# Folding the sample chunk of a state-space group into the prompt schedule of a hybrid decoder layer

## The diff under test

The sample unit and the first prompt unit of the next group have their P, C and Z pieces in the four steps of k=4 together (in front of the loop for the first group). The sample chunk becomes the first of five steps of a joint unit, which carry the pieces of k=2 and the N and O of the last prompt unit and of the sample unit of the group before. N comes after three P instead of one, and O ahead of C. The sample unit's convolved features get a place of their own, in the first part of the tile `ofm`; the convolution's diagonals are built in two steps instead of one; the output weights of a group are requested one step later.

```diff
+    fm_s = ofm.rearrange("p a b -> p (a b)")[:, 0:320].rearrange("p (a b) -> p a b", a=5)
...
     def slots(u):
         g, k = UNITS[u]
-        v = u - 1 if k != 1 else u - 6
-        P, C, Z = [[(n, u + 1, i) for i in range(m)] if u < 19 else [] for n, m in (("P", 5), ("C", 5), ("Z", 3))]
-        N, O = [[(n, v, i) for i in range(m)] if v >= 0 else [] for n, m in (("N", 1), ("O", 8))]
+        nxt = u + 1 if k < 4 else u + 2
+        P, C, Z = pieces("P", nxt), pieces("C", nxt), pieces("Z", nxt)
         if k == 1:
-            return [P[:1] + N + P[1:3], P[3:4] + O + P[4:5], C, Z]
-        return [P[:1] + N + P[1:3],
-                P[3:4] + O[0:1] + P[4:5] + O[1:4],
-                C[:2] + O[4:5] + C[2:4] + O[5:6] + C[4:],
-                Z[:1] + O[6:7] + Z[1:2] + O[7:8] + Z[2:]]
+            N, O, Ns, Os = pieces("N", u - 2), pieces("O", u - 2), pieces("N", u - 6), pieces("O", u - 6)
+            return [P[:2], P[2:4] + N, P[4:] + Ns + O[:6], O[6:] + Os + C[:4], C[4:] + Z]
+        N, O = pieces("N", u - 1), pieces("O", u - 1)
+        Ps, Cs, Zs = [pieces(n, u + 1) if k == 4 else [] for n in "PCZ"]
+        return [Ps + P[:3] + N, P[3:4] + O[0:1] + P[4:5] + O[1:4], O[4:] + Cs + C[:4], C[4:] + Zs + Z]
+
+    def steps(g):
+        s = slots(5 * g + 1)
+        out = [(5 * g, 0, 17 * g, 0, 64, s[0])]
+        for k in range(1, 5):
+            us = s[1:] if k == 1 else slots(5 * g + k)
+            out += [(5 * g + k, k, 17 * g + 4 * k - 3 + c, c, 128, us[c]) for c in range(4)]
+        return out
+
+    def fmb(u):
+        g, k = UNITS[u]
+        return fm_s if k == 0 else fm[(k - 1) % 2]
 
-    FRONT0 = [("P", 0, cc) for cc in range(5)] + [("C", 0, cc) for cc in range(5)] + [("Z", 0, j) for j in range(3)]
+    FRONT0 = [p for n in "PCZ" for u in (0, 1) for p in pieces(n, u)]
...
-                if k == 1 and c == 2 and g:
+                if k == 1 and c == 3 and g:
                     pool.wait_ge(sem("oj"), 8 * TPOS[5 * g - 5] + 8)
                     pool.dma_start(out=wout, in_=woutssd_d[g].rearrange("(j p) d -> p j d", p=128)).then_inc(sem("w_out"), 16)
                 if k == 3 and g < 3:
-                    for i in ((), (0, 1, 2), (), (3, 4))[c]:
+                    for i in ((), (0, 1, 2), (3, 4), ())[c]:
                         load_w(g + 1, i)
...
-                if k == 4 and c == 0 and g < 3:
-                    ssd_consts_dve(g + 1)
-                for p in us[0 if k == 0 else c]:
+                if k == 4 and c < 2 and g < 3:
+                    ssd_consts_dve(g + 1, c)
+                for p in pc:
                     ssd_tail_dve(p)
```

More of the change, by code:

```diff
@@ L423, in tok @@
         return (TP, 64) if k == 0 else ((k - 1) * 512, 512)
-    def unit_chunks(u):
-        g, k = UNITS[u]
-        return [(17 * g, 0, 64)] if k == 0 else [(17 * g + 4 * k - 3 + c, c, 128) for c in range(4)]
     def acol(K):
@@ L435, in build, with pieces @@
     TPOS = {u: i for i, u in enumerate(TORDER)}
+    PIECES = {"P": 5, "C": 5, "Z": 3, "N": 1, "O": 8}
+    def pieces(n, u):
+        return [(n, u, i) for i in range(PIECES[n])] if 0 <= u < 20 else []
     def slots(u):
         g, k = UNITS[u]
-        v = u - 1 if k != 1 else u - 6
-        P, C, Z = [[(n, u + 1, i) for i in range(m)] if u < 19 else [] for n, m in (("P", 5), ("C", 5), ("Z", 3))]
-        N, O = [[(n, v, i) for i in range(m)] if v >= 0 else [] for n, m in (("N", 1), ("O", 8))]
+        nxt = u + 1 if k < 4 else u + 2
+        P, C, Z = pieces("P", nxt), pieces("C", nxt), pieces("Z", nxt)
@@ L443, in slots @@
         if k == 1:
-            return [P[:1] + N + P[1:3], P[3:4] + O + P[4:5], C, Z]
-        return [P[:1] + N + P[1:3],
-                P[3:4] + O[0:1] + P[4:5] + O[1:4],
-                C[:2] + O[4:5] + C[2:4] + O[5:6] + C[4:],
-                Z[:1] + O[6:7] + Z[1:2] + O[7:8] + Z[2:]]
-    FRONT0 = [("P", 0, cc) for cc in range(5)] + [("C", 0, cc) for cc in range(5)] + [("Z", 0, j) for j in range(3)]
-    TAIL = [(n, v, i) for v in (19, 15) for n, m in (("N", 1), ("O", 8)) for i in range(m)]
@@ L452, in build @@
-    ORDER = FRONT0 + [p for u in range(20) for s in slots(u) for p in s] + TAIL
+            N, O, Ns, Os = pieces("N", u - 2), pieces("O", u - 2), pieces("N", u - 6), pieces("O", u - 6)
[3 more added lines that the diff above has]
+        return [Ps + P[:3] + N, P[3:4] + O[0:1] + P[4:5] + O[1:4], O[4:] + Cs + C[:4], C[4:] + Zs + Z]
@@ new lines, in steps @@
+    def steps(g):
[9 more added lines that the diff above has]
+    FRONT0 = [p for n in "PCZ" for u in (0, 1) for p in pieces(n, u)]
+    TAIL = [p for v in (19, 15) for n in "NO" for p in pieces(n, v)]
@@ L453, in build @@
+    ORDER = FRONT0 + [p for g in range(4) for s in steps(g) for p in s[5]] + TAIL
     BANK = {p: i for i, p in enumerate(ORDER)}
-    PIECES = {"P": 5, "C": 5, "Z": 3, "N": 1, "O": 8}
     USED = {"P": "xraw", "C": "fm", "Z": "sz", "N": "rstd", "O": "sx"}
@@ L458, in number @@
         return PIECES[p[0]] * (TPOS[p[1]] if p[0] in "NO" else p[1]) + p[2]
[L460 to L464, removed]
     def half(K):
@@ L488, in ssd_sp @@
             load_hs(0, b)
[L489 to L499, removed]
+        for g in range(4):
+            sp.wait_ge(sem("cvo"), 10 * g + 5)
+            sp.dma_start(out=convs_d[:, g], in_=conv0s).then_inc(sem("st_convs"), 16)
+            if g < 3:
+                sp.wait_ge(sem("st_convs"), 16 * g + 16)
+                sp.dma_start(out=conv0s, in_=conv0_d[:, g + 1]).then_inc(sem("c_conv0"), 16)
+            for b in range(16):
                 store_hs(g, b)
@@ L502, in ssd_sp @@
                     load_hs(*divmod(16 * g + b + 3, 16))
[L503 to L507, removed]
+            sp.wait_ge(sem("cvo"), 10 * g + 10)
+            sp.dma_start(out=convp_d[:, g], in_=convo).then_inc(sem("st_convp"), 16)
+            sp.wait_ge(sem("hT"), 16 * (g + 1))
+            sp.dma_start(out=ssdp_d[g], in_=hT).then_inc(sem("st_ssdp"), 16)
         for name in ("st_convp", "st_ssdp", "st_convs"):
@@ L563, in ssd_pool @@
         ssd_mask_pool(1)
[L564 to L572, removed]
+        pool.wait_ge(sem("pp"), 10)
+        pool.dma_start(out=wout, in_=woutssd_d[0].rearrange("(j p) d -> p j d", p=128)).then_inc(sem("w_out"), 16)
+        for g in range(4):
+            for u, k, K, c, T, _ in steps(g):
+                if k == 0:
+                    ssd_mask_pool(K + 2)
+                    continue
                 b = K - 17 * g - 1
@@ L604, in ssd_pool @@
                         load_w(g + 1, i)
-            if k == 4:
-                pool.wait_ge(sem("gates"), g + 1)
-                pool.tensor_tensor(out=sqs, in0=ysamp[g % 2], in1=ysamp[g % 2], op=ALU.mult).then_inc(sem("sqs"), 1)
+            pool.wait_ge(sem("gates"), g + 1)
+            pool.tensor_tensor(out=sqs, in0=ysamp[g % 2], in1=ysamp[g % 2], op=ALU.mult).then_inc(sem("sqs"), 1)
     def ssd_pre_pe():
@@ L692, in ssd_pe @@
         ssd_pre_pe()
[L693 to L698, removed]
+        for g in range(4):
+            for u, k, K, c, T, pc in steps(g):
+                F = fmb(u)
                 c0 = 128 * c
@@ L711, in ssd_pe @@
                 tr.then_inc(sem("tr"), 1)
+                for p in pc[:1]:
+                    ssd_piece(p)
                 b = K - 17 * g - 2
-                ps_ = us[0 if k == 0 else c]
-                ssd_piece(ps_[0])
                 if b >= 0:
                     ssd_sample_state_pe(g, b)
-                for p in ps_[1:]:
+                for p in pc[1:]:
                     ssd_piece(p)
                 ssd_late_pe(u, g, k, K, c, T)
[L720 to L724, removed]
+            ssd_sample_state_pe(g, 15)
         for p in TAIL:
@@ L742, in ssd_late_pe @@
         Y = ps[6 + K % 2]
-        tx, M, Cs, F = Tx, dec[K % 2], eA[K % 3], fm[u % 2]
+        tx, M, Cs, F = Tx, dec[K % 2], eA[K % 3], fmb(u)
         if K >= 2:
@@ L846, in ssd_piece_act @@
             act.wait_ge(sem("cj"), 5 * u + i + 1)
[L847 to L850, removed]
+            if k == 0 and g and i == 0:
+                act.wait_ge(sem("oj"), 8 * TPOS[u - 2] + 8)
+            if k and 4 * g + k >= 3 and i == 0:
+                before = 17 * g + 4 * (k - 2) if k > 2 else 17 * g - 9 + 4 * k
+                act.wait_ge(sem("y"), before + 1)
+                act.wait_ge(sem("tr"), before + 1)
+            act.activation(out=fmb(u)[:, i, :n], in_=bank[:, :n], func=AF.Silu, bias=cwb[:, g, i, 4:5], scale=1.0).then_inc(sem("fm"), 1)
         elif kind == "Z":
@@ L894, in ssd_act @@
                 act.activation(out=Tx[:T], in_=ps[3].bitcast(BF16)[:T, 0:512], func=AF.Copy).then_inc(sem("tx"), 1)
-                ahead = c + 1 < len(cl)
-                if ahead:
+                if c < 3:
                     ssd_exp_ahead(K)
-                for p in us[0] + us[1] if k == 0 else us[c]:
+                for p in pc:
                     ssd_piece_act(p)
-                if not ahead:
+                if c == 3:
```

(26 more changed lines are left out.)

## The program it belongs to

```
x += 0.5 * swiglu(rms(x))
h = rms(x);  u, z, xBC, dt = split(h @ w_in)
S5 part : diagonal complex state, scan, GLU
SSD part: 24 heads x 64 in 4 groups, state 128, chunks of 128
  xBC = silu(causal_conv4(xBC) + bias);   x, B, C = split(xBC)
  acum = cumsum(dt * a) within the chunk
  y    = (C B^T * exp(acum_l - acum_s), causal) @ (dt x)  +  exp(acum) * (C @ state)
  state = exp(acum_end) * state + B^T @ (exp(acum_end - acum) * dt x)
  y    = (y + D x) * silu(z);   o = y * rsqrt(mean_group(y^2) + eps) * w
x += concat(o_s5, o_ssd) @ w_out
x += 0.5 * swiglu(rms(x));  y = rms(x)
```

## Where the time went without the edit

| | us |
|---|---|
| median of the timed runs | 2271.64 |
| profiled execution | 2277.18 |
| its span | 2275.0 |
| TensorE busy | 1778.2 (78%) |
| VectorE busy | 1088.2 (48%) |
| ScalarE busy | 723.6 (32%) |
| GpSimd busy | 487.0 (21%) |
| SSD chunk steps, about | 630 to 1460 |

### Profiler output for the unedited kernel

The page is one execution under the profiler, slowest core; times in us unless marked ns, Lnnn a source line. Parts: engine busy times, 40 slices in busy tenths (PEclk is TensorE's granted clock), DMA queues, the critical chain, the costliest instruction groups (busy, mean ns, idle before and its releaser), DMA issues.

```text
span 2275.0 us, 33560 instructions; the slowest of 8 cores (2242.5 to 2275.0 us)
## 1 busy us (share of the span) xinstructions
PE 1778.2 (78%) x10654; PEld 836.8 (37%) x10654; DVE 1088.2 (48%) x1964; ACT 723.6 (32%) x1520; POOL 487.0 (21%) x543
## 2 busy tenths in 40 slices
PE   2999999998477687868868776531457999999997
PEld 0344444443333343333334333211222444444443
DVE  1433233336135654674565456358978433233346
ACT  3211111134266445544554644120224211111134
POOL 1000000000035435652563445300621000000000
PEclk9999999998688788979888888665568999999998
DMA  9604112000464634553654464315223705011003
GB/s 224 95 1 66 19 16 41 1 1 1 66 84 71 100 64 79 85 87 57 95 88 81 58 69 63 58 42 58 43 55 51 116 1 74 11 25 32 1 16 138
DMA packets 107067, 132.78 MB, mean 58 GB/s; under 512 B 15468, under 2 KB 88940, under 8 KB 105836
## 3 DMA queue, kind: packets, MB, share of 16 engines
q0 software_dynamic: 31104, 48.81, 14.3%
q10 hardware_dynamic: 26656, 24.97, 11.8%
q1 hardware_dynamic: 49140, 56.86, 9.7%
HBM read 151.22 MB, written 27.61 MB: 79 GB/s over the span
## 4 chain that ended last, share of the span: by engine, by line
PE 66%; DVE 9%; ACT 7%; DMA 6%; issue 6%; POOL 2%; POOLq 1%; SPq 1%; ACTq 1%; DVEq 0%
PE ps L374 14%; PE ps L350 14%; PE ps L357 14%; PE ps L664 8%; PE ps L688 4%; PE ps L673 3%; ACT arena L812 3%; DMA arena<-a_scr 2%; PE ps L289 2%; DMA x<-xT 2%; DMA ssds<-arena 1%; PE ps L1099 1%; PE ps L1318 1%; PE ps L760 1%; ACT L812 1%
## 5 line engine op out<-in xcount | busy, mean ns | idle before, releaser
L405 DVE TENSOR_TENSOR arena<-ps,arena 128x512 bf16<-128x512 f32 (+1 forms) x220 | 131.5, 598 | 484.1 <-PE ps L357 462.0
L350 PE MATMUL ps<-h,arena 128*128 128x512 bf16 (+1 forms) x1760 | 353.4, 344 | 5.3 <-ACT arena L386 3.0
L386 ACT ACTIVATE arena<-ps 128x512 f32<-128x512 f32 (+1 forms) x220 | 114.9, 522 | 753.5 <-PE ps L350 752.4
L357 PE MATMUL ps<-h,arena 128*128 128x512 bf16 (+1 forms) x1760 | 352.3, 343 | 0.5 <-DVE arena L405 0.5
L374 PE MATMUL ps<-arena 128*128 128x512 bf16 (+1 forms) x1760 | 329.5, 342 | 6.7 <-ACT arena L271 3.9
L664 PE MATMUL ps<-h,arena 128*128 128x512 bf16 (+1 forms) x1280 | 284.5, 375 | 54.7 <-ACT arena L844 24.6
L413 DVE SCALAR_TENSOR_TENSOR x<-ps,x 128x512 f32<-128x512 f32 (+1 forms) x320 | 188.9, 597 | 144.0 <-PE ps L374 143.1
L374 PEld LDWEIGHTS ps<-arena 128*128 128x128 bf16 x1760 | 152.1, 98 | 179.6 <-issue 20.9
L350 PEld LDWEIGHTS ps<-h,arena 128*128 128x128 bf16 x1760 | 151.7, 98 | 174.0 <-issue 9.2
L357 PEld LDWEIGHTS ps<-h,arena 128*128 128x128 bf16 x1760 | 151.7, 98 | 169.2 <-issue 4.8
L664 PEld LDWEIGHTS ps<-h,arena 128*128 128x128 bf16 x1280 | 119.2, 108 | 193.0 <-issue 102.5
(11 more groups left out here) (243 smaller groups left out, 2035.0 us busy)
## 6 DMA issues: line engine op xcount, KB each, us to landing
arena<-a_scr ACTq DMA_DIRECT2D x31, 768.0 KB, 13.3
arena<-ssd SPq DMA_DIRECT2D x64, 192.0 KB, 3.5
ssds<-arena SPq DMA_DIRECT2D x64, 192.0 KB, 4.8
arena<-ffn_wg POOLq DMA_DIRECT2D x12, 768.0 KB, 22.7
arena<-ffn_wu POOLq DMA_DIRECT2D x12, 768.0 KB, 31.5
arena<-ffn_wd POOLq DMA_DIRECT2D x6, 1536.0 KB, 43.9
x<-xT SPq DMA_DIRECT2D x8, 1056.0 KB, 22.6
arena<-w_ssd POOLq DMA_DIRECT2D x32, 256.0 KB, 7.5
```

The lines of the kernel that those rows point to most:

```text
L350: mm = pe.matmul(pg[:, :w], wg_s[b][:, kc, fc * 128:(fc + 1) * 128], h[:, kc, t0:t0 + w], start=(kc == 0), stop=(kc == 7))
L357: mm = pe.matmul(pu[:, :w], wu_s[b][:, kc, fc * 128:(fc + 1) * 128], h[:, kc, t0:t0 + w], start=(kc == 0), stop=(kc == 7))
L386: act.activation(out=sg[n % 2][:, :w], in_=ps[n % 2][:, :w], func=AF.Silu).then_inc(sem("sgd"), 1)
L405: dve.tensor_tensor(out=actb[T % 2][:, fc, :w], in0=ps[2 + n % 2][:, :w], in1=sg[n % 2][:, :w], op=ALU.mult).then_inc(sem("prod"), 1)
```

## On the chip

Faster: a run takes 1.0% less time than it did.

The ratio of the time after to the time before is 0.990, with a 95% interval of 0.987 to 0.993: about 23 us of 2272 us, where 87 were forecast. The profiled execution after has a span of 2259.4 us on its slowest core, against 2275.0.

What follows compares the result with a forecast made beforehand. The prediction held the kernel bound, where the change acts, by uneven filling of its chunk steps, not by one engine. Its sum: 2272 - 75 - 16 - 6 + 10 = 2185 us, range 2150 to 2222 us.

Steps and rivals of the forecast that it cites:

- one pool of 69 us of full-clock TensorE work: Last unit, sample chunk and first prompt unit together: 117.4 us before, 69 us of it TensorE busy time weighted by clock.
- The assumed share: At group boundaries: the third prompt unit's share, 0.78, turns 69 us of work into 88 us; 92 taken.
- That term, forecast at 75 us: Work spread over nine steps at each of three group boundaries: 25 us less at each, 75 us.
- The forecast's strongest way to no gain: Last unit: TensorE waits behind ScalarE's evictions through three banks while weights stall groups; about 2250 us; within 2% 0.12.
- Its other half, a stall of 18 us per group on the output weights: Start of each new group: the output weight transfer stalls it by its full 18 us.
- where 10 were allowed for: Output weights requested a step later, taking 18.0 us to land: 10 us counted back against the gain.
- The smaller terms: Outside the boundary term: 16 us for the norm's move in otherwise unchanged units, about 6 us in the first group.
- Moving the norm behind three projections: Otherwise unchanged units: covers part of TensorE's 56.2 us wait for GpSimd's squares; 16 us gained.
- The first group's term: First group: projections move ahead of a 12.7 us wait, worth about 6 us.

## Afterwards

### Why the prediction was wrong

The main cause. The change moves the 13 long pieces (projections, convolutions, gates) of the first prompt unit out of the sample step into the last unit of the group ahead, and the sample step falls from 28.4 us to 4.4; sample chunk and first prompt unit together went from 73 us to 48 to 59 in each of three groups, a gain of 63 us. But the last unit, which now holds these pieces for two units, went from 44 to 60.6 us, 49 us lost in three groups. The net gain at the boundaries is 14 us, and the whole kernel is 1.0% faster (ratio 0.990, 0.987 to 0.993).

The step that failed. The forecast took the last unit, the sample chunk and the first prompt unit as one pool of 69 us of full-clock TensorE work and assumed that it would run at the share of an ordinary unit (the third of a group), 0.78, in about 92 us. It ran in 109.5 and 108.1 us at two boundaries and 120.1 at the first, a share near 0.6, the same as before (69 of 117). The size of the pool was right: after the change, too, busy time times clock is 44.69 x 0.80 + 4.40 x 1.00 + 34.91 x 0.83 = 69 us. At 0.78 the last unit's 35.8 us of it would take 46 us and the other 33.4 us 43; they took 60.6 and 48 to 59 us. That term, forecast at 75 us, measured 14. The assumed share was the step that failed: the forecast did not ask in which order the other engines meet the pieces.

What the last unit's 16 us are. About 9 of them came back in two experiments. With the five sample projections put behind the norm instead of ahead of the prompt's, the last unit fell by 5.6 us and the kernel went from a ratio of 0.990 to 0.982: in front, they fill the three rotating banks, TensorE stands for 4.3 us until ScalarE gets to evictions, and the norm starts 17.2 us into its step, 10.1 after the edit. Before the change TensorE had such a stall too (6.14 us), but no prompt projections stood behind it. With the convolution diagonals of the later groups left out, the last unit fell by 3.7 us on average and the ratio to 0.982 as well: eight of them ran for 4.64 us on VectorE ahead of the additions that free TensorE's banks. That run takes the work away, which the layer needs; that it would cost nothing behind the additions is not shown. With both, and a separate tile for the sample chunk's decay rows, which by itself does nothing for this unit, it took 51.9 us, and the ratio was 0.970. The common point, read from the order of the rows, is an engine that works its list in order. The Trainium skill, "PSUM — Partial Sum Buffer", section "Engine vs sequencer instructions", says that the queues of ScalarE, VectorE and GpSimd are strictly first in, first out. The trace agrees: the additions started at 1012.94 us, as the last diagonal was ending. The other 10 us over an ordinary unit's 42 are left with all three edits; the trace puts 4.6 of them into the step with the sample convolutions (16.1 us, 11.5 in an ordinary unit), under 3 into the one with the sample gates (10.7, 8.0) and 3 into the first step (16.1, 13.1). No run took these apart. By its steps the last unit grew by 1.7, 6.8, 5.7 and 2.0 us (before: 17.0, 8.6, 10.3 and 8.5); the edits took 2.6 us off the first and 6.3 off the second, and none off the third and fourth. Part of the rest is more work: the unit's 35.8 us of full-clock TensorE work are 4 more than an ordinary unit's 31.8, which at a share of 0.78 would be 5 us, an estimate.

With all three edits the kernel took 2201 us, 44 less than the 2245 estimated for the change alone; the forecast had missed by 64.

The forecast's strongest way to no gain had the first of these causes, the sample pieces in front: ScalarE evicting sample and prompt pieces through three banks. It was priced at 2250 us and a change within 2% was given a chance of 0.12; the time is 0.990 x 2272 = 2249 us. That the price fits is partly luck, since VectorE's diagonals and the transfers had a part in it that the forecast did not name. Its other half, a stall of 18 us per group on the output weights, did not happen: they landed in 11.4 us and cost 3.6 us in all, where 10 were allowed for.

A term that was missing. The 28 us sample step had covered transfers. Without it, ScalarE waited 17.1 us at the three boundaries, where it had not waited before, for the 768 KB of decay rows, requested only when the sample chunk frees one of two tiles (32.2 us in all, with a first wait that the kernel before had too), and the store of the final state took 10.5 us to land instead of 2.3. With a tile of its own for the sample chunk the waits fell to 4.5 us in all, the store to 2.4, the three boundaries' sample chunks and first units by 10 us, and the kernel to about 2236 us, some 9 less than the 2245 estimated for the change alone (two executions, no interval). The Trainium skill, "DMA: Bandwidth & Descriptors", section "Issuing engines are not separate DMA queues", says that transfers started by different engines share the same 16 DMA engines and interleave. The trace agrees: the store, started by SyncE, slowed from 2.3 to 10.5 us and came back to 2.4 when ScalarE requested its rows at other times.

The smaller terms. Moving the norm behind three projections was to give 16 us. The wait on GpSimd's squares did fall, from 56.2 to 6.3 us, but the norm then waited 31.7 us for ScalarE to empty a bank: the first two steps of an ordinary unit took 21.9 us before and 22.1 after (second group, k=2: 14.0 + 7.9 before, 13.0 + 9.1 after). The second and third units together went from 351.3 to 341.5 us in four groups, of which 7 us are a single step. The first group's term was 6 us and measured 3 (76.2 us before; 52.9 after, beside a start that lies 20.7 us later).

The clock was not a cause by itself. The granted clock of the last unit rose from 0.69 to 0.80 while its time rose from 44.5 to 61.0 us; with all three edits it was 0.99 in the second step of that unit, which had no stall left. The clock did have a price, at most 9 us: the unit's 44.69 us of TensorE work at 0.80 are 35.8 at full speed. No run parted that from the stalls.

### What to carry to other kernels

When work is moved into a thinly filled stage, price the stage by the order in which each in-order engine will meet the pieces, not by the share of busy time that a neighbouring stage reaches: here 63 us were gained where the work came from and 49 lost where it went. Pieces that need quick eviction belong behind the long ones when they share few banks and the evicting engine comes late, and work that nobody waits for soon is a candidate for a place behind the additions that free banks, which was not run here. A long step that is shortened uncovers the transfers that ran under it; look at what is requested in it.

### What was not expected of the hardware

A transfer's landing time did not follow its size: the same 192 KB store landed in 2.3 us in the kernel before, in 10.5 us after, and once in 21.72 us, while the 768 KB of output weights became faster, 18.0 to 11.4 us. The waits that this made were not steady: in the second group the second prompt step behind the sample chunk took 24.8 us after the change (median of the cores), and 19.4 and 15.3 us in two kernels whose edits had nothing to do with transfers. Within the one execution it took 18.1 to 31.2 us from core to core; with a decay tile of its own for the sample chunk it took 17.9 to 18.2 us on all eight. Why the cores differ was not tried.
